# Fences in place of barriers, and weight buffers shared by the GEMMs of a phase

**Trace summary.** One profiled execution on the slowest core, in us unless ns is written; L12 is line 12 of the kernel. 1 busy time (PEld: TensorE's weight loads), 2 busy tenths in 40 slices (PEclk: granted clock), 3 DMA queues, 4 the chain that ended last, 5 costly groups with the idle time before them and its releaser, 6 DMA issues.

```text
span 7287.5 us, 95121 instructions; the slowest of 8 cores (7235.5 to 7287.5 us)
## 1 busy us (share of the span) xinstructions
PE 5317.8 (73%) x33912; PEld 2964.2 (41%) x33912; DVE 2392.8 (33%) x3587; ACT 1962.0 (27%) x3673; POOL 540.8 (7%) x237
## 2 busy tenths in 40 slices
PE   1325955996999997344443467987899895999893
PEld 1123432443444554222222223443444584444583
DVE  0052445442112224555555011434333213333212
ACT  0041333333322344566665300001111102111003
POOL 0000000000000000233332000000000000000000
PEclk9557976997999997555555778998999997999996
DMA  9937323323443443111111344255555584555686
GB/s 135 150 121 110 85 70 91 78 63 64 87 87 81 87 103 89 50 45 45 45 45 33 97 116 112 62 145 156 77 75 70 88 133 112 72 71 70 92 132 216
DMA packets 826337, 666.25 MB, mean 91 GB/s; under 512 B 263182, under 2 KB 777366, under 8 KB 814422
## 3 DMA queue, kind: packets, MB, share of 16 engines
q0 software_dynamic: 426992, 292.37, 28.9%
q1 hardware_dynamic: 398888, 367.80, 17.0%
HBM read 805.02 MB, written 147.41 MB: 131 GB/s over the span
## 4 chain that ended last, share of the span: by engine, by line
PE 64%; DMA 13%; ACT 8%; issue 7%; DVE 7%; DVEq 0%; ACTq 0%; SPq 0%; POOL 0%; POOLq 0%
PE ps L429 23%; PE ps L462 19%; PE ps L1186 9%; PE ps L1211 8%; DMA wa_u<-w_ada 3%; ACT Eb_u L906 2%; DVE nms_u L386 1%; ACT njs_u L354 1%; DVE t_u L959 1%; DMA YP<-ypo_u 1%; DMA XBC<-xo_u 1%; DMA wgx_u<-w_in 1%; DMA fx_u<-X 1%; DMA vt_u<-VV 1%; ACT ysb_u L969 1%
## 5 line engine op out<-in xcount | busy, mean ns | idle before, releaser
L429 PE MATMUL ps<-HT_u,wgx_u 128*128 128x512 bf16 (+3 forms) x4480 | 844.1, 352 | 97.4 <-DMA wgx_u<-w_in 86.5
L1186 PE MATMUL ps<-H_u,wug_u 128*128 128x512 bf16 (+2 forms) x4224 | 686.2, 323 | 40.0 <-DMA wug_u<-w_up 40.0
L462 PE MATMUL ps<-wtwd_u,U_u 128*128 128x256 bf16 x5632 | 619.3, 274 | 44.6 <-DMA wtwd_u<-w_dn 44.6
L429 PEld LDWEIGHTS ps<-HT_u,wgx_u 128*128 128x128 bf16 x4480 | 421.0, 99 | 520.1 <-issue 104.9
L1211 PE MATMUL ps<-H_u,wua_u 128*128 128x512 bf16 x2816 | 622.2, 379 | 0.0
L462 PEld LDWEIGHTS ps<-wtwd_u,U_u 128*128 128x128 bf16 x5632 | 552.9, 98 | 111.4 <-issue 45.5
L462 PE MATMUL ps<-wsh_u,HT_u 128*128 128x512 bf16 (+1 forms) x2304 | 517.6, 381 | 27.8 <-DMA wsh_u<-w_in 27.8
L1186 PEld LDWEIGHTS ps<-H_u,wug_u 128*128 128x128 bf16 x4224 | 346.0, 98 | 396.2 <-issue 46.2
L429 PE MATMUL ps<-HT_u,wsh_u 128*128 128x512 bf16 (+1 forms) x2560 | 493.2, 348 | 0.0
L1211 PEld LDWEIGHTS ps<-H_u,wua_u 128*128 128x128 bf16 x2816 | 270.6, 98 | 311.5
L354 ACT ACTIVATE njf_u<-nxf_u 128x2048 bf16<-128x2048 f32 (+1 forms) x18 | 34.3, 1908 | 1183.0 <-DMA nxf_u<-X 1153.9
(11 more groups left out here) (266 smaller groups left out, 6713.3 us busy)
## 6 DMA issues: line engine op xcount, KB each, us to landing
wa_u<-w_ada POOLq DMA_DIRECT2D x24, 2048.0 KB, 21.5
wua_u<-w_up POOLq DMA_DIRECT2D x44, 1024.0 KB, 9.1
wug_u<-w_up POOLq DMA_DIRECT2D x44, 1024.0 KB, 13.3
wtwd_u<-w_dn POOLq DMA_DIRECT2D x16, 2816.0 KB, 29.3
wgx_u<-w_in POOLq DMA_DIRECT2D x20, 2048.0 KB, 17.3
nxs_u<-x SPq DMA_DIRECT2D x32, 1024.0 KB, 4.9
wsh_u<-w_in POOLq DMA_DIRECT2D x16, 2048.0 KB, 16.3
XBC<-xo_u SPq DMA_DIRECT2D x32, 544.0 KB, 2.7
```

The source lines that it names most:

```text
L429: i_ = e.matmul(PS[bank][:, 0:n], wg[s][:, kc, jb * 128:(jb + 1) * 128], aps[kc][0], start=(kc == 0), stop=(kc == KC - 1))
L462: i_ = e.matmul(PS[bank][0:n, 0:w], aps[kc][0], wt[s][:, kc, 0:w], start=(kc == 0), stop=(kc == KC - 1))
L1186: i_ = e.matmul(PS[bank][:, 0:n], wg_[s_][:, kc, jb * 128:(jb + 1) * 128], H2[:, kc, t0:t0 + n], start=(kc == 0), stop=(kc == 15))
```

**Old kernel.**

- time, median of 2 runs: 7567.05 us (7526.19 to 7607.91)
- the profiled execution's own time: 7289.04 us
- its span, slowest core: 7287.5 us
- PE (TensorE) busy: 5317.8 us, 73%
- DVE (VectorE) busy: 2392.8 us, 33%
- ACT (ScalarE) busy: 1962.0 us, 27%
- granted TensorE clock, mean of the core: 0.838 of full speed
- second projection, xBC blocks (1209 to 1690 us): PE busy 468.02 of 481 us, granted clock 0.99
- PE idle until wtdt (dt weights of the second projection): 17.7 us
- PE idle until wgso, wgpo, wtwo (merge phase): 46.6, 39.3 and 20.5 us

**Computes.**

```python
h = modulate(x, norm1_w, sh1, sc1)               # (b, l, 2048)
proj = h @ w_in                                  # 12352 columns
dt_raw, xbc, z, v, g_ssd, g_pool = split(proj)   # 64, 4096, 2048, 2048, 2048, 2048
xbc = silu(dwconv_axis1(xbc, conv_w, conv_b))    # 3 taps along the tokens
dt = softplus(dt_raw + dt_bias)
...
merged = (sigmoid(g_ssd) * (y_ssd @ w_ssd_out)
          + sigmoid(g_pool) * (y_pool @ w_pool_out))
x = x + g1 * (merged @ w_o)
```

**Modification.**

`fence` takes a copy of all semaphore totals, and each Buf made from then on begins with this copy as its writers. In `proj_phase` and in the merge phase fences stand where barriers stood, or nothing does; the barrier at the end of each phase stays. The weight buffers (wsh, w5) are made once at the start of a phase, and its GEMMs share them by way of `wset`. The gate row g1t gets a Buf of its own. `_waits` and `_record` are as before.

```diff
--- before.py
+++ after.py
@@ -23,12 +23,15 @@
 EPS = 1e-6
 
 
+_FENCE = [{}]
+
+
 class Buf:
     __slots__ = ("name", "w", "r", "excl")
 
     def __init__(self, name, excl=False):
         self.name = name
-        self.w = {}
+        self.w = dict(_FENCE[0])
         self.r = {}
         self.excl = excl
 
@@ -124,6 +127,9 @@
         self.total[s] += 16
         self._record((s, self.total[s]), reads, writes)
         self.ninst += 1
+
+    def fence(self):
+        _FENCE[0] = {s: v for s, v in enumerate(self.total) if v > 0}
 
     def barrier(self):
         for eng in self.engs:
@@ -662,12 +668,14 @@
             Ttot = sum(s["T"] for s in segs)
             HT = ph.enter_context(SBT("HT", [128, 16, Ttot], BF16))
             BHT = Buf("HT")
+            wsh = [ph.enter_context(SBT(f"wsh{i}", [128, 16, 512], BF16)) for i in range(2)]
+            Bwsh = [Buf("wsh0"), Buf("wsh1")]
             c0 = 0
             for si, s in enumerate(segs):
                 s["c0"] = c0
                 with ExitStack() as ph2:
                     norm_mod_T(ph2, s["rows"], s["gm"], s["sh"], HT, BHT, c0, f"s{si}")
-                    K.barrier()
+                    K.fence()
                 c0 += s["T"]
             if debug:
                 HTD = dscr(f"HTD{_uid[0]}", [128, 16, Ttot], BF16)
@@ -709,8 +717,8 @@
                              [Bacc], [Bxo[r]])
                         K.dma(sp, s["xbc_dst"](j), xo[r][:, 0:no], f"xo{r}", reads=[Bxo[r]])
                 run(fm_gemm(sub, w_in, C_XBC, nxb, 16, lambda kc, t0, n, c0s=c0s: (HT[:, kc, c0s + t0:c0s + t0 + n], [BHT]),
-                        tiles, epi, f"x{si}"))
-                K.barrier()
+                        tiles, epi, f"x{si}", wset=(wsh, Bwsh)))
+                K.fence()
                 sub.close()
             sub = ExitStack()
             sp_t = [sub.enter_context(SBT(f"spt{i}", [128, 64], F32)) for i in range(4)]
@@ -739,8 +747,8 @@
                 K.dma(sp, s["dt_dst"](t0, n), dto[r][0:n, :], f"dto{r}", reads=[Bdto[r]])
             run(tm_gemm(sub, w_in, C_DT, 64, 16,
                     lambda kc, c: (HT[:, kc, c[0]["c0"] + c[1]:c[0]["c0"] + c[1] + c[2]], [BHT], c[2]),
-                    allch, epi_dt, "dt"))
-            K.barrier()
+                    allch, epi_dt, "dt", wset=(wsh, Bwsh)))
+            K.fence()
             sub.close()
             if full:
                 s = segs[0]
@@ -748,8 +756,6 @@
                 sw = ExitStack()
                 wbs = mk_wb(sw, "s", nx=3)
                 sub = ExitStack()
-                wsh = [sub.enter_context(SBT(f"wsh{i}", [128, 16, 512], BF16)) for i in range(2)]
-                Bwsh = [Buf("wsh0"), Buf("wsh1")]
                 zo = [sub.enter_context(SBT(f"zo{i}", [128, 512], BF16)) for i in range(2)]
                 Bzo = [Buf("zo0"), Buf("zo1")]
                 cz = [0]
@@ -1075,6 +1081,8 @@
         def T_(name, shape, dt):
             return ph.enter_context(SBT(name, shape, dt))
         merged = T_("merged", [128, 16, T2], BF16)
+        w5 = [T_(f"w5{i}", [128, 16, 512], BF16) for i in range(2)]
+        Bw5 = [Buf("w50"), Buf("w51")]
         Byin = Buf("yin")
         Bmg = Buf("merged")
         gt = [T_(f"gt{i}", [128, 512], BF16) for i in range(2)]
@@ -1101,15 +1109,17 @@
                                                         ALU.add), [Btmp, Bmg], [Bmg])
             return epi
         with ExitStack() as sub:
-            run(fm_gemm(sub, w_so, 0, 16, 16, lambda kc, t0, n: (yin[:, kc, t0:t0 + n], [Byin]), tiles2, mk(GS, True), "so"))
-            K.barrier()
+            run(fm_gemm(sub, w_so, 0, 16, 16, lambda kc, t0, n: (yin[:, kc, t0:t0 + n], [Byin]), tiles2, mk(GS, True), "so",
+                        wset=(w5, Bw5)))
         K.dma(sp, yin[:], YP[:, :, :].rearrange("j p t -> p j t"), "yin", writes=[Byin])
         with ExitStack() as sub:
-            run(fm_gemm(sub, w_po, 0, 16, 16, lambda kc, t0, n: (yin[:, kc, t0:t0 + n], [Byin]), tiles2, mk(GP, False), "po"))
-            K.barrier()
+            run(fm_gemm(sub, w_po, 0, 16, 16, lambda kc, t0, n: (yin[:, kc, t0:t0 + n], [Byin]), tiles2, mk(GP, False), "po",
+                        wset=(w5, Bw5)))
+        K.fence()
         suby.close()
         g1t = T_("g1t", [128, D], F32)
-        K.dma(sp, g1t[:], GBS[:, 0, :], "g1t", writes=[B_gb])
+        Bg1 = Buf("g1t")
+        K.dma(sp, g1t[:], GBS[:, 0, :], "g1t", writes=[Bg1])
         xr = [T_(f"xr{i}", [128, 512], F32) for i in range(3)]
         xo2 = [T_(f"xo2{i}", [128, 512], F32) for i in range(2)]
         Bxr = [Buf("xr0"), Buf("xr1"), Buf("xr2")]
@@ -1125,13 +1135,13 @@
             r = idx % 2
             xr_, Bxr_ = xr[idx % 3], Bxr[idx % 3]
             K.op(dve, lambda e: e.tensor_tensor(xo2[r][0:n, 0:w], PS[bank][0:n, 0:w], g1t[0:n, ct * 512:ct * 512 + w],
-                                                ALU.mult), [PSB[bank], B_gb], [Bxo2[r]])
+                                                ALU.mult), [PSB[bank], Bg1], [Bxo2[r]])
             K.op(dve, lambda e: e.tensor_tensor(xo2[r][0:n, 0:w], xo2[r][0:n, 0:w], xr_[0:n, 0:w], ALU.add),
                  [Bxo2[r], Bxr_], [Bxo2[r]])
             K.dma(sp, X2[t0:t0 + n, ct * 512:ct * 512 + w], xo2[r][0:n, 0:w], f"xo2{r}", reads=[Bxo2[r]])
         with ExitStack() as sub:
             run(tm_gemm(sub, w_o, 0, D, 16, lambda kc, c: (merged[:, kc, c[0]:c[0] + c[1]], [Bmg], c[1]), chunks2, epi_o, "wo",
-                    pre=pre_o))
+                    pre=pre_o, wset=(w5, Bw5)))
             K.barrier()
     if stop_after <= 6:
         return finish(nc, K, es, out, sp)
```

**Forecast.** TensorE was taken to bound the kernel, waiting for the newest store before each second-projection block: 7567 - 140 + 394 + 90 + 120 + 58, about 8090, taken as 8070 us, range 7850 to 8220.

**After the run.** New time over old: 1.0845, so slower.

The kernel became slower: 8200.37 us (median of 11 runs) against 7543.36 us for the kernel before (10 runs); the ratio is 1.0845, with a 95% interval of 1.0814 to 1.0876. In the profiled executions the spans are 7897.6 and 7287.5 us, 610 us apart. Part of the executions of either kernel ran in a slower state, in which the cores of one die or both show a lower granted clock; the medians include them, the ratio and the profiles do not.

A forecast was written before the change was run, and what follows sets the result against it.

The forecast's parts named there:

- The wait per block: Second projection's xBC blocks: TensorE waits for the previous block's store, 12.7 us 31 times, 394 us; late weight loads 120 us.
- The clock after each gap: Second projection's xBC blocks: after idle time the first tile takes 2.9 us more each time, 90 us.
- dt: Second projection's dt stage: each of 17 chunks waits for a store, some 3.4 us, 58 us in all.
- The gain: TensorE's waits at phase ends: prefetching across the fences and not draining stores give back about 140 us.
- the three costs: Second projection: block and weight-load waits (394 and 120 us), slower first tiles (90 us), dt store waits (58 us).
- The other side of the forecast: Second projection: lagging evictions cover the waits, so only the prefetch counts, about 7430 us; given little chance.

**Why the prediction was right in its direction and its main mechanism, and where a size was off.**

The prediction said 8070 us against 7567, 500 us more, in a range of 7850 to 8220; measured were 8200.37 us, and 610 us more by the profiles.

**The cause.** The changed kernel takes 610 us more in the profile because the fence's copy of semaphore totals is kept in a Buf's writers for good, and every wait for a DMA semaphore asks for the total of that moment. In the second projection the xBC stores use semaphores that the copy holds. TensorE, through the activations HT and the weight buffers, waited for the newest store before each block, and the weight loads waited for it too. With these stores on semaphores of their own, and nothing else changed, the span was 7338.5 us in place of 7897.6, and TensorE waited for no store in that stage: the cause is shown, not only argued, and it is worth 559 us. The same rule in dt, whose stage stayed at 97 us there, makes up the rest.

**The wait per block: right.** The prediction read 12.7 us of epilogue from the last block before, where nothing ran beside it, and put it 31 times on the path (394 us), with a weight load of 17.3 us more at 7 group starts (120 us), 514 in all. TensorE waited 12.5 us at 24 blocks and 28.1 us at 7, 497 in all. With only the weight buffers freed of the copy, the stage fell by 81 us and TensorE still waited 431.2 us for stores, so the larger part is what HT, the buffer of the activations, carried.

**The clock after each gap: right.** 90 us were forecast, from a first tile that took 6.3 us where the next took 3.5, at each of 31 gaps. Measured: 552 us of busy TensorE instead of 475, 77 us. After each gap the granted clock is 0.50 of full speed, the 1.2 GHz level, for some 3 to 6 us, then 1.00. The Trainium skill, page "TensorE: Matmul & The Clock Gate", section on the HAM clock gate, says that an idle array falls back to 1.2 GHz and is granted 2.4 GHz again after a busy stretch; the trace agrees.

**dt: right.** 58 us were forecast for 17 waits on a store; the stage grew from 42.3 to 92.6 us, 50 us. TensorE waited 65.7 us in it for the dt stores, 17 times.

**The gain: the step that failed.** The prediction let prefetching and undrained stores give back 140 us. The first projection lost 1.9 us, the norm of the second gained 15.1 and the merge phase 19.0: 32 us. These 108 us too many are as much as the whole difference between the 500 us forecast and the 610 of the profiles. The other misses cancel: the three costs came out 38 us smaller than forecast, 20.6 us more were lost in stages whose code is the same, and the prediction had rounded its sum down by 20 us. That the measured median lies inside the range, 20 us below its upper end, is thus in part luck. There were four errors in the gain.

- It counted nearly all the idle time before the xBC matmuls as if earlier issue removed it. In the first projection TensorE waited 71.9 us for weights before and still 33.9 us after. The wait of 31.3 us at the start of the far tokens went. Of the 40.6 us in the context tokens most stayed, since their 256 tokens give TensorE 8.8 us of work per group of weights (53.1 us for six groups) and the load of a group, 2048 KB, took 17.3 us.
- It said that the first projection would keep its overlap, since HT and the weights are made there ahead of any fence. They are, and TensorE waits for no store there. But the far tokens' raw, acc and xo are made behind a fence that holds the store semaphores, so ScalarE's evictions waited 82.6 us for stores and TensorE waited 27.9 us for evictions: a weight group took some 58.3 us instead of 52.0, which makes 38 us over the six. When each engine waited for the fence's copy only once per Buf, the groups took 52.0 us again and the first projection 610.1 us, 34 less than before the change. Here is one such eviction of the changed kernel:

```profile
809.43 1.99 ACT L704 ACTIVATE raw_u<-ps 128x512 bf16<-128x512 f32 x3 [2.76 <-DMA XBC<-xo_u]
```

- In the merge phase the weights of w_pool_out are ready early, but the activations are loaded into the one yin tile after the last matmul of w_ssd_out, and TensorE still waited for them, 35.2 us, where it had waited 39.3 us for the weights. The prediction named this and took off too little for it. Only the wait for w_o went, 20.5 us before.
- It counted the wait for the dt weights, some 18 us, as gained. Their load is held back by the newest store like the others, and the wait is still 17.8 us (17.7 before).

**The other side of the forecast: ruled out.** It was that evictions lag anyway and cover the waits, at 7430 us. Something like it holds only where the epilogue's tiles alone carry the copy: with HT and the weight buffers clean the stage took 526 us and the kernel 1.0031 (1.0001 to 1.0061) of the time before. In the changed kernel TensorE itself waits, and nothing covers that.

**Sharing the weight buffers** was the strongest rival cause. It was kept in the kernel with separate store semaphores (the xBC stage took 474 us, 492.5 before the change) and in the one in which each engine waits for the copy once (a span of 7257.6 us, 7287.5 before the change), so no cost of it shows here.

One might want to wait for the copy at the value it was taken at. The Trainium skill, page "DMA: Bandwidth & Descriptors", section "Why a DMA increments its semaphore by 16 and not by 1", warns against this way of counting: with two DMAs in flight on one semaphore a count can be reached before the earlier one has fully landed. No run here shows it.

**What to carry to other kernels.**

A dependency that is "everything so far" has to be taken once and then dropped: if it stays with a buffer and is evaluated against counters that still grow, each use becomes a wait for the newest work, here 12.5 us for each of 31 blocks. Look at which semaphores are reused behind the fence, and at who touches the buffer (in the second projection the copy in TensorE's operands and the weight buffers cost 540 us, in the epilogue's own tiles some 50, since TensorE goes on while PSUM banks are free). Before counting idle time as a gain from earlier loads, ask whether a load can be covered at all by the work beside it, here 17.3 us by 8.8.

**What was not expected of the hardware.**

Weight loads that are issued early take bandwidth from the norm they run beside. ScalarE's wait for the first far tokens, in the kernel before and in the changed one:

```profile
428.40 1.91 ACT L354 ACTIVATE njs_u<-nxs_u 128x2048 bf16<-128x2048 f32 x1 [13.84 <-DMA nxs_u<-x]
```

```profile
453.37 1.91 ACT L360 ACTIVATE njs_u<-nxs_u 128x2048 bf16<-128x2048 f32 x1 [24.55 <-DVE nss_u L358]
```

The two weight loads issued at 411.4 us took 32.8 us to land (16.8 us is the median over the kernel). The first load of the far tokens, issued beside them at 436.7 us, was in use 16.7 us later; in the kernel before, issued at 422.4 us with no weight load beside it, 6.0 us later. ScalarE's idle time there grew by the same 10.7 us. The stores of the second projection show it too: with the weight buffers alone freed of the copy, TensorE waited 18.6 to 20.9 us for a store that ran beside a weight load, 12.3 to 13.8 us for the others. That the transfers share the DMA engines is how these traces are read, not isolated by a run.

The second surprise is the measurement in which all matmuls were slow: spans of 11419.2 and 7339.5 us for the same kernel, that whose barriers also empty the fence's copy, with no wait to explain it. A low granted clock goes with it: 0.50 to 0.57 on seven cores, 0.84 in the other measurement. The eighth core has 0.821 on record and matmuls just as slow, so its recorded clock does not tell its speed. Why the clock was low stays open.
